# Expert weights in a mixture-of-experts step: expert number and new-flag read once a step and kept in registers

### What does this kernel compute?

```python
    def expert_block(args):
        tb, gb, e = args
        xb = h[tb]
        hid = jax.nn.silu(xb @ w_exp_gate[e]) * (xb @ w_exp_up[e])
        return (hid @ w_exp_down[e]) * gb[:, None].astype(h.dtype)

    outs = lax.map(expert_block, (tok.reshape(n_blk, MOE_BLOCK), gw.reshape(n_blk, MOE_BLOCK), blk_e))
    routed = jnp.zeros_like(h).at[tok].add(outs.reshape(m_rows, d))
    shared = (jax.nn.silu(h @ w_sh_gate) * (h @ w_sh_up)) @ w_sh_down
    return routed + shared
```

### What was edited?

The sync engine reads expert and flag of both lanes by one function, `what`, and hands the values to the functions that load gate and up, and later down. At the head of a round it reads steps 0 and 1 of that round. Within a round it reads an even step between the down loads of the step two before it and its own gate and up loads, and an odd step just ahead of the down loads of the step two before it. The three conditional parts of a round, which stood one behind the other, are now nested, each in the one before. The first step's values are read ahead of the loop for its gate and up, and once more at the head of the first round. The same loads are issued, in the same order, under the same waits.

```diff
--- before.py
+++ after.py
@@ -1432,11 +1432,13 @@
                 def is_new(b, j):
                     return sp.value_load(fresh[:, bass.ds(LANES * b + j, 1)], min_val=0, max_val=1)
 
-                def gate_up_weights(i, c):
+                def what(i, c):
+                    return [(expert_of(sp, 6 * i + c, j), is_new(6 * i + c, j)) for j in range(LANES)]
+
+                def gate_up_weights(i, c, lanes):
 
                     b, here = 6 * i + c, gu_in[c % 2]
-                    for j in range(LANES):
-                        e, new = expert_of(sp, b, j), is_new(b, j)
+                    for j, (e, new) in enumerate(lanes):
                         with sp.If(new > 0):
                             if c:
                                 sp.wait_ge(s["gu"], b - 1 + NT)
@@ -1446,11 +1448,10 @@
                                 sp.wait_ge(s["gu"], b - 1 + NT)
                             sp.sem_inc(here, 32)
 
-                def down_weights(i, c):
+                def down_weights(i, c, lanes):
 
                     b, here = 6 * i + c, dn_in[c % 2]
-                    for j in range(LANES):
-                        e, new = expert_of(sp, b, j), is_new(b, j)
+                    for j, (e, new) in enumerate(lanes):
                         with sp.If(new > 0):
                             sp.wait_ge(s["dn"], 2 * b - 2 + DN0)
                             load_down(sp, wslot[c % 2][j], weights_of("w_exp_down", e), here)
@@ -1459,16 +1460,23 @@
                             sp.sem_inc(here, 16)
 
                 nb = trips(sp)
-                gate_up_weights(0, 0)
+                gate_up_weights(0, 0, what(0, 0))
                 with sp.Fori(0, ROUNDS) as i:
-                    for h in range(3):
+
+                    def trip(h, even, odd):
                         with sp.If(nb > 3 * i + h):
-                            gate_up_weights(i, 2 * h + 1)
+                            gate_up_weights(i, 2 * h + 1, odd)
                             sp.wait_ge(s["go"], 3)
-                            down_weights(i, 2 * h)
+                            down_weights(i, 2 * h, even)
+                            following = what(i, 2 * h + 2)
                             with sp.If(nb > 3 * i + h + 1):
-                                gate_up_weights(i, 2 * h + 2)
-                            down_weights(i, 2 * h + 1)
+                                gate_up_weights(i, 2 * h + 2, following)
+                            then = what(i, 2 * h + 3) if h < 2 else None
+                            down_weights(i, 2 * h + 1, odd)
+                            if h < 2:
+                                trip(h + 1, following, then)
+
+                    trip(0, what(i, 0), what(i, 1))
                 for u in range(2):
                     sp.wait_ge(scat[u], 16 * nb)
                 load_sample(sp)
```

### Where does the old version spend its time?

One profiled execution on the slowest core, in us unless ns is written; L12 is line 12 of the kernel. 1 busy time (PEld: TensorE's weight loads), 2 busy tenths in 40 slices (PEclk: granted clock), 3 DMA queues, 4 the chain that ended last, 5 costly groups with the idle time before them and its releaser, 6 DMA issues.

```text
span 1267.2 us, 18716 instructions
## 1 busy us (share of the span) xinstructions
PE 1133.8 (89%) x5505; PEld 450.5 (36%) x5505; DVE 511.1 (40%) x1178; ACT 185.3 (15%) x385; POOL 326.4 (26%) x320
## 2 busy tenths in 40 slices
PE   3899999998869998789999999999797988989965
PEld 1334444465423444233333333333232322323322
DVE  3103133045512546834444444344333434334457
ACT  2100100145500121011111111011100101011101
POOL 1100000000001001054445444444343443344400
PEclk9899999999888999899999999999998999899978
DMA  9965441199058000389999989897999989998495
GB/s 338 380 262 209 171 132 49 56 314 337 4 141 327 39 34 5 149 327 406 367 379 395 345 353 347 332 369 302 412 363 411 382 356 413 369 370 338 180 392 242
DMA packets 68412, 351.66 MB, mean 278 GB/s; under 512 B 14135, under 2 KB 14195, under 8 KB 34918
## 3 DMA queue, kind: packets, MB, share of 16 engines
q1 hardware_dynamic: 48766, 309.94, 63.9%
q0 software_dynamic: 18320, 37.07, 7.8%
q10 hardware_dynamic: 1240, 3.78, 0.8%
HBM read 336.03 MB, written 34.13 MB: 292 GB/s over the span
## 4 chain that ended last, share of the span: by engine, by line
PE 31%; DMA 13%; issue 5%; SPq 4%; DVE 3%; POOL 0%; ACT 0%; POOLq 0%; DVEq 0%
PE psum L1384 22%; DMA sb_stream<-w_exp_up 12%; PE psum L1410 8%; SPq L730 1%; DMA sb_stream<-expert_rows 1%; PE psum L1390 1%; SPq L1298 1%; SPq L1433 1%; DVE sb_work L2125 1%; DMA sb_work<-h_rows,sb_piece 1%; PE psum L1323 1%; DVE sb_work L2095 0%; DVE sb_x L2103 0%; PE psum L1339 0%; DVE sb_work L2102 0%
## 5 line engine op out<-in xcount | busy, mean ns | idle before, releaser
L1357 POOL DMA_INDIRECT sb_work<-h_rows,sb_piece x220 | 243.7, 1108 | 220.4 <-DVE sb_piece L1347 165.8
L1384 PE MATMUL psum<-sb_stream,sb_h2T 128*64 128x512 f32 x832 | 201.2, 627 | 32.4 <-DMA sb_stream<-w_exp_up 32.3
L1384 PE MATMUL psum<-sb_stream,sb_convg 128*64 128x512 f32 x832 | 189.3, 597 | 5.9 <-DMA sb_stream<-w_exp_up 4.0
L1410 PE MATMUL psum<-sb_stream,sb_hbuf 128*64 128x512 f32 x832 | 187.4, 592 | 0.0
L1520 POOL DMA_INDIRECT expert_rows<-sb_attn,sb_row x52 | 53.4, 1027 | 197.8 <-DVE sb_attn L1845 196.8
L1384 PEld LDWEIGHTS psum<-sb_stream,sb_h2T 128*64 128x64 f32 x832 | 57.2, 143 | 128.2 <-issue 127.7
L1410 PEld LDWEIGHTS psum<-sb_stream,sb_hbuf 128*64 128x64 f32 x832 | 59.6, 137 | 118.4 <-issue 118.3
L643 PE MATMUL psum<-sb_hT,sb_stream 128*128 128x512 f32 x192 | 87.2, 610 | 3.5 <-DMA sb_stream<-w_in 3.5
L1384 PEld LDWEIGHTS psum<-sb_stream,sb_convg 128*64 128x64 f32 x832 | 55.2, 137 | 97.5 <-issue 94.1
L707 PE MATMUL psum<-sb_stream,sb_hT 128*128 128x512 f32 x192 | 86.2, 606 | 0.0
L1585 ACT ACTIVATE sb_hbuf<-psum 128x256 f32<-128x256 f32 x53 | 20.4, 384 | 422.5 <-PE psum L1384 421.1
(11 more groups left out here) (332 smaller groups left out, 1097.2 us busy)
## 6 DMA issues: line engine op xcount, KB each, us to landing
sb_stream<-w_exp_gate SPq DMA_DIRECT2D x65, 1024.0 KB, 7.3
sb_stream<-w_exp_up SPq DMA_DIRECT2D x65, 1024.0 KB, 9.8
sb_stream<-w_exp_down SPq DMA_DIRECT2D x65, 1024.0 KB, 14.3
sb_stream<-w_ada SPq DMA_DIRECT2D x12, 2048.0 KB, 17.5
sb_stream<-expert_rows SPq DMA_DIRECT2D x7, 2048.0 KB, 20.2
sb_stream<-w_in SPq DMA_DIRECT2D x6, 2048.0 KB, 15.4
sb_stream<-cache_k SPq DMA_DIRECT2D x8, 1024.0 KB, 11.8
sb_stream<-cache_v SPq DMA_DIRECT2D x8, 1024.0 KB, 15.2
```

Source lines behind the costliest of these rows:

```text
L1357: pool.indirect_dma_start(xg[:, u, g * PD:(g + 1) * PD], None, h_pieces, bass.IndirectOffsetOnAxis(ap=piece[:, u, g:g + 1], axis=0), bound ...
L1384: last = pe.matmul(psum[lo:lo + LANE, 0, :].rearrange("p (a n) -> p a n", a=2), xT[c % 2][:, k, lo:lo + LANE], gu[j][:, k, :, :], start=(k ...
L1410: last = pe.matmul(psum[lo:lo + LANE, 4 + n, :], hidT[:, k, lo:lo + LANE], dn[j][:, k, n * 512:(n + 1) * 512], start=(k == 0), stop=(k == 1))
```

### What were the times without the change?

| | |
|---|---|
| median of 3 runs | 1267.62 us (1267.19 to 1273.59) |
| the profiled execution | 1269.02 us, span of its trace 1267.2 us |
| TensorE matmuls busy | 1133.8 us (89% of the span) |
| VectorE busy | 511.1 us (40%) |
| GpSimd busy | 326.4 us (26%) |
| mean granted TensorE clock | 0.952 of full speed |
| moved by DMA | 351.66 MB, mean 278 GB/s |
| loads of w_exp_gate, w_exp_up, w_exp_down | 65 issues of 1024 KB each |

### Faster or slower?

New time over old: 1.0081, so slower.

The changed kernel takes 1278.05 us (median of 8 runs, 1270.66 to 1282.82), the kernel before 1266.99 us (8 runs, 1262.54 to 1273.59): ratio 1.0081, 95% interval 1.0047 to 1.0116, so 11 us slower. The profiled execution spans 1277.1 us, where 1267.2 us stood.

A forecast was written before the change was run, and what follows sets the result against it. The prediction took TensorE (busy 90.97 of 100 us) and the DMA (share 0.96) as close limits. Of at most 18 us off 15 waits for the up matrix it credited 4.5 us, round heads nearly nothing: 1263 us, range 1253 to 1271.

The forecast's parts named there:

- The cost of a read: On the sync engine, reading one lane's expert and new-flag costs 1.2 us; half the reads go, 2.4 us a step.
- The engine reaches the loop's jump some 3 us earlier: Head of a round: 3 us saved before the jump, four lanes (4.8 us) read after; lane 0 about half a microsecond later.
- the way to a slower kernel: Nine round heads: down-slot wait eats the saving, first load up to 3.6 us later, four stall, 1277 us; slower: chance 0.10.
- The DMA is nearly full: Expert stage, late stretch: DMA share 0.96 at 385 GB/s, so only a quarter of 18 us, 4.5 us, is credited.
- Lane 1 sooner: After TensorE frees a slot, lane 1's load follows 1.2 us sooner; 15 waits shrink at most 18 us, 4.5 us taken.
- the rival: Slower case at round heads: late first loads, four stalls, 1277 us including a clock falling after longer stalls; slower: chance 0.10.

### Why was the prediction wrong?

The forecast was 1263 us (1253 to 1271), and 1278.05 us were measured beside 1266.99 us of the kernel before. The main cause: at the head of a round, between the loop's jump and the round's first weight load, the sync engine now reads four lanes, two steps' worth, where it read one. Steps are counted from 0, six to a round. In the profiled execution three of the heads lose 6.28, 6.72 and 7.88 us, at steps 7, 25 and 49. At the first of them the load leaves 3.5 us later behind the freeing of the down slot, the place in SBUF that a down matrix is loaded into (12.82 us against 9.35), the DMA runs dry (69 GB/s for 5 us, 260 before), TensorE waits 4.8 us where it waited 0.3, and its clock falls. With only the head's reads put back lane by lane, each just ahead of its own loads, the kernel took 1262.8 us beside 1268.6 us of the kernel before; with three such reads added to the kernel before, and nothing else, 1286.7 us.

- **The cost of a read, right.** I took 1.2 us a lane. In the changed kernel one value follows the other by 0.65 us, two to a lane, 1.3 us. The load instruction alone takes 0.27 us, and address, check and the hops between them the rest. The Trainium skill, DMA: Bandwidth & Descriptors, section on latency and other measured facts, gives a floor of about 600 ns for such a load; here the instruction alone is well below that, and only the whole read of a value comes near it.
- **"The engine reaches the loop's jump some 3 us earlier": the step that failed.** The prediction set time saved ahead of the jump against the reads behind it, and came to a load half a microsecond late. At the one head whose rows I had read (near 890 us), 2.86 us were indeed saved (8.10 us from the gate load to the jump before, 5.24 now), the reads cost 3.87 us more and the jump 0.6 us more: 1.6 us late, and there the stall did not grow. But the down loads ahead of the jump must wait until TensorE frees the down slot, and no read that is saved ahead of that wait counts. The sync engine's waits show where it went: over the whole loop, not at the heads alone, it waited 8.5 us for the down slot before, and now 38.6 us. At the first head that stalls only 0.76 us were saved behind the wait, against 3.86 us of reads and 0.37 us of jump: 3.5 us late, and not 0.5. The prediction had this as the way to a slower kernel, at 1277 us, and gave it one chance in ten. The mechanism was right, but that its 1277 us lie so near the 1278 us is luck in part: it reckoned with four heads at 3.6 us each and 4.5 us won elsewhere, and there were three heads at 6.3 to 7.9 us, with 8.1 us won inside rounds and 2.2 us behind the loop.

The sync engine's waits for the down slot between 560 and 1200 us, of the kernel before and then of the changed kernel (total us, times, longest):

```profile
SPq L734 <- PE psum L1410: 7.3, 5, 5.6
SPq L1459 <- PE psum L1410: 1.2, 5, 0.3
```

```profile
SPq L734 <- PE psum L1410: 21.7, 12, 4.9
SPq L1460 <- PE psum L1410: 16.9, 15, 2.7
```

- **"The DMA is nearly full", right on average and wrong where it mattered.** A share of 0.96 over 100 us hides the 5 us at a head in which the queue has run out of loads. There a late first load delays everything behind it: at the first head that stalls the DMA's share fell to 0.25, the load left 4.3 us later behind the slot it fills (4.60 us against 0.28), and TensorE's wait grew by 4.5 us.
- **Lane 1 sooner, undersized.** With the values in registers the second lane's loads follow the first's 1.3 us sooner, and the prediction credited 4.5 us. Two stalled steps inside a round, 21 and 47, shrank by 3.71 and 4.36 us, 8.1 us together, and 6.4 us in the kernel before with lane 1 alone moved ahead inside rounds.
- **A gain that is handed on.** At the third head it takes two things. Before, step 47 took 16.69 us, and the jump ran in the shadow of that stall; the load at the head left as soon as its own slot was free (1139.89, load at 1140.08). Now step 47 takes 12.33 us, and the load leaves 13.6 us after the down slot is free, 4.73 us behind its own slot: the 4.36 us won are lost again with 7.88. Neither alone does this: with lane 1 moved ahead inside rounds and one lane read at the head, step 47 shrank by 3.65 us and step 49 didn't grow; with three lanes more read at the head and step 47 as before, step 49 grew by 0.11 us.
- **The nested conditions, a term left out.** The prediction put nothing down for them. Behind the last step the first load after the loop leaves 2.2 us sooner than before, and as much sooner in the kernel before with nested conditions alone, which took 1265.1 us beside 1268.6.
- **The clock.** Behind a wait of 4.8 us the granted clock was 0.52, of the two levels (1.2 and 2.4 GHz) the lower, and 8 matmuls took 3.68 us instead of 1.94. The prediction named this in the rival and left it out of the sum. The Trainium skill, TensorE: Matmul & The Clock Gate, section on HAM oscillation, tells of waits for DMA that leave the next group of matmuls with the slow clock; the trace agrees, with 1.74 us at this head.

What stays open: why only some heads lose by a late load, and how the lead of 5.8 us of the kernel with the head put back splits up. In its profile 2.2 us of it come behind the last step, by the nested conditions.

### What carries over to other kernels?

Reading ahead is only ahead if there is something to run it behind: a read hoisted to the top of a loop body, behind the loop's jump and before the first load, lies on the path in full unless the engine is ahead of what it waits for, so issue the first load there with the least that it needs and read the rest behind it. Before setting saved time against added time, look for a wait between the two: time saved ahead of a wait on another engine does not reach the other side. And look at the DMA's share over a few microseconds around the issue that moves, not over the stage.

### What did the runs show of the hardware?

The jump back to the head of the sync engine's loop takes 5.05 to 7.05 us ahead of a round, about as long as reading four lanes (eight values at 0.65 us, 5.2 us), and it varied within one execution (5.65, 6.26, 5.88, 5.86 and 5.87 us in the changed kernel). In each of 30 jumps it ended 1.0 to 1.5 us after the last 8 KB packet of the instruction queue in it. A stall of 4.8 us cost 1.74 us more by the lower clock behind it.
